# Layer norms whose sum and 1/std stay in PSUM, centred and scaled on VectorE, in a conditioned hybrid decoder layer on eight cores

## The diff under test

Mean and 1/std are no longer copied to SBUF and folded into one shift. The sum stays in bank 6 of PSUM, and ScalarE's Exp writes 1/std into bank 7, over the sum of squares. VectorE makes each slice in two instructions: `ln_center` (x minus sum/1024, operand in PSUM) and `ln_scale` (times 1/std, operand in PSUM, in place). GpSimd's addition and VectorE's `ln_shift` are gone; GpSimd keeps the sums, but for the last addition of the last tile, which TensorE takes over by one more matmul. Bank 6 and 7 belong to one tile until its last `ln_scale`: the next mean matmul waits for it (`v_ln`). Mean and msq are issued apart, after kd 1 and kd 2. The samples go third in `ORDER1`; their norm is done in two wide VectorE instructions and the mean and msq stand in the last tile at kd 0, those of the third 512 tile at kd 3. The rest of that tile's norm falls on the start of w_up, whose first six groups are reordered: tiles 0 and 1 for two f, then tile 2 and the samples. Two more blocks of w_out get a place of their own, where u was (`wo5`), loaded once w_in's last groups are done; so the ring moves two blocks ahead, and w_up's first two blocks are loaded before the sums instead of behind them.

```diff
-ORDER1 = [(0, 512), (512, 512), (1024, 512), (2048, 16), (1536, 512)]
+ORDER1 = [(0, 512), (512, 512), (2048, 16), (1024, 512), (1536, 512)]
...
-        for cb, h in ((1, 1), (2, 0), (2, 1), (3, 0), (3, 1)):
+        for cb, h in ((1, 1), (2, 0), (2, 1)):
...
-        up_order = lambda q: ([(f, t) for f in range(8) for t in (0, 1, 2, 4)] + [(f, 3) for f in range(8)] if q == 0
+        up_order = lambda q: ([(f, t) for f in range(2) for t in (0, 1)] + [(f, t) for f in range(2) for t in (2, 4)]
+                              + [(f, t) for f in range(2, 8) for t in (0, 1, 2, 4)] + [(f, 3) for f in range(8)] if q == 0
...
+            def ln_mean(L, p, order):
...
+                    pe.wait_ge(L["l_sum"], 7 * sums_before(order, p + 1) - (1 if (L is LN[1] and p == 5) else 0))
                 if p >= 1:
-                    pe.wait_ge(L["v_stat"], 4 * (p - 1) + 3)
+                    pe.wait_ge(L["v_ln"], 8 * p)
+                elif L is LN[1]:
+                    pe.wait_ge(LN[0]["v_ln"], 40)
+                pairs = [(ones, X1(kk, t0, n)) for kk in range(8)] if n == NS else [(ones, lacc[p % 2][:, 0:n])]
+                if L is LN[1] and p == 5:
+                    pe.wait_ge(v_res, 168)
+                    pairs.append((ones, X1(7, t0, n)))
+                mm(pe, pb[6][:, 0:n], pairs).then_inc(L["p_mean"], 1)
+            def ln_msq(L, p, order):
...
-                    if kd == 1 and p >= 1:
-                        ln_stats(LN[0], p - 1, ORDER1)
+                    if p in (1, 3) and kd == 1:
+                        ln_mean(LN[0], p // 2, ORDER1)
+                    if p in (1, 3) and kd == 2:
+                        ln_msq(LN[0], p // 2, ORDER1)
+                    if p == 4 and kd in (0, 3):
+                        ln_mean(LN[0], 2 + kd // 3, ORDER1)
+                        ln_msq(LN[0], 2 + kd // 3, ORDER1)
...
-                        pe.wait_ge(LN[0]["a_ln"], [16, 32, 48, 72, 56][t])
+                        pe.wait_ge(LN[0]["a_ln"], [16, 32, 56, 72, 40][t])
...
-                    if q == 0 and j == 1:
-                        ln_stats(LN[0], 4, ORDER1)
+                    if q == 0 and j == 5:
+                        ln_mean(LN[0], 4, ORDER1)
+                        ln_msq(LN[0], 4, ORDER1)
...
-                A(lrstd[p % 2][:, 0:n], lrstd[p % 2][:, 0:n], AF.Exp, scale=-0.5).then_inc(L["a_rstd"], 1)
+                A(pb[7][:, 0:n], lmsq[:, 0:n], AF.Exp, scale=-0.5).then_inc(L["a_rstd"], 1)
...
-                    if q == 0 and 5 <= j < 21 and j % 2 == 1:
-                        ln1_out(4, (j - 5) // 2)
+                    if q == 0 and 11 <= j < 27 and j % 2 == 1:
+                        ln1_out(4, (j - 11) // 2)
...
-            def ln_shift(L, p, order):
-                n = order[p][1]
-                dve.wait_ge(L["a_rstd"], 2 * p + 2)
-                if p >= 2:
-                    dve.wait_ge(L["l_ln"], 8 * (p - 1))
-                stt(lnmr[p % 2][:, 0:n], lmean[:, 0:n], -1.0, lrstd[p % 2][:, 0:n], ALU.mult, ALU.mult).then_inc(L["v_stat"], 1)
...
-                tt(lt1[j % 4][:, 0:n], X1(kk, t0, n), lrstd[p % 2][:, 0:n], ALU.mult).then_inc(L["v_ln"], 1)
+                stt(lt1[j % 4][:, 0:n], pb[6][:, 0:n], -1.0 / 1024, X1(kk, t0, n), ALU.mult, ALU.add).then_inc(L["v_c"], 1)
+
+            def ln_scale(L, p, kk, order):
+                n = order[p][1]
+                xn = lt1[(8 * p + kk) % 4][:, 0:n]
+                dve.wait_ge(L["v_c"], 8 * p + kk + 1)
+                dve.wait_ge(L["a_rstd"], 2 * p + 2)
+                tt(xn, xn, pb[7][:, 0:n], ALU.mult).then_inc(L["v_ln"], 1)
+
+            def ln_beside(L, p, kd, order):
+
+                if kd == 1:
+                    ln_moments(L, p, order)
+                if kd == 2:
+                    ln_center(L, p, 0, order)
+                    ln_center(L, p, 1, order)
+                    ln_var(L, p, order)
+                if kd == 3:
+                    ln_center(L, p, 2, order)
+                    ln_scale(L, p, 0, order)
+                    ln_scale(L, p, 1, order)
...
+                if kd == 7:
+                    ln_center(L, p, 7, order)
+                    ln_scale(L, p, 6, order)
+                    ln_scale(L, p, 7, order)
...
-                load_blocks(pool, b + 5, b + 8)
+                if kb < 3:
+                    load_blocks(pool, b + 5, b + 8)
+            load_blocks(pool, B_OUT[2, 1], B_OUT[2, 1] + 1)
+
+            pool.wait_ge(p_g, NI)
+            pool.wait_ge(p_h, NI)
+            pool.wait_ge(p_b, NI)
+            for i in (3, 4):
+                pool.dma_start(out=wo5[i], in_=wblk_d[D_OUT + i + 3].rearrange("p (k c) -> p k c", c=256)).then_inc(d_wo[i], 16)
+            load_blocks(pool, B_UP[0][0], B_UP[0][2])
...
-            def ln_add(L, p, kk, order):
-                n = order[p][1]
-                xn = lt1[(8 * p + kk) % 4][:, 0:n]
-                pool.wait_ge(L["v_stat"], 4 * p + 4)
-                pool.wait_ge(L["v_ln"], 8 * p + kk + 1)
-                pool.tensor_tensor(out=xn, in0=xn, in1=lnmr[p % 2][:, 0:n], op=ALU.add).then_inc(L["l_ln"], 1)
...
-            for p in range(5):
-                ln_tile(LN[0], p, ORDER1)
-            load_blocks(pool, B_UP[0][0], B_DN[0][0] + 1)
-            for kk in range(8):
-                ln_add(LN[0], 4, kk, ORDER1)
-            load_blocks(pool, B_DN[0][1], len(blocks))
+            for p in range(5):
+                for kd in range(8):
+                    ln_sum(LN[0], p, kd, ORDER1)
+            load_blocks(pool, B_UP[0][2], len(blocks))
```

More of the change, by code:

```diff
@@ L165, in build_program @@
         d_out = sem("d_out")
-        d_wo = [sem(f"d_wo{i}") for i in range(3)]
+        d_wo = [sem(f"d_wo{i}") for i in range(5)]
         d_x = [sem(f"d_x{i}") for i in range(7)]
@@ L182, in build_program @@
         mm_o, v_xs, v_dns = (sem(n) for n in ("mm_o", "v_xs", "v_dns"))
-        LN = [dict((n, sem(f"{n}{j}")) for n in ("v_x", "a_lsq", "p_mean", "p_msq", "v_stat", "a_rstd", "v_ln", "l_ln", "l_sum", "a_ln", "v_sv")) for j in range(2)]
+        LN = [dict((n, sem(f"{n}{j}")) for n in ("v_x", "a_lsq", "p_mean", "p_msq", "v_stat", "a_rstd", "v_c", "v_ln", "l_sum", "a_ln", "v_sv")) for j in range(2)]
         mm_up, a_rl, v_h, mm_dn, v_res = sem("mm_up"), sem("a_rl"), sem("v_h"), sem("mm_dn"), sem("v_res")
@@ L247, in build_program @@
         lacc = [dtf[:, i * 512:(i + 1) * 512] for i in range(2)]
-        lrstd = [Ub32[:, 3072 + i * 512:3584 + i * 512] for i in range(2)]
-        lnmr = [Ub32[:, 4096 + i * 512:4608 + i * 512] for i in range(2)]
+        sqt4 = small.bitcast(BF16)[:, 0:128].rearrange("p (k t) -> p k t", t=NS)
         lt1 = [Ub32[:, 5120 + i * 512:5632 + i * 512] for i in range(4)]
@@ L531, in ln_stats @@
                 else:
-                    pe.wait_ge(L["l_sum"], 7 * sums_before(order, p + 1))
+                    pe.wait_ge(L["l_sum"], 7 * sums_before(order, p + 1) - (1 if (L is LN[1] and p == 5) else 0))
                 if p >= 1:
-                    pe.wait_ge(L["v_stat"], 4 * (p - 1) + 3)
-                mm(pe, pb[6][:, 0:n], [(ones, X1(kk, t0, n)) for kk in range(8)] if n == NS else [(ones, lacc[p % 2][:, 0:n])]).then_inc(L["p_mean"], 1)
+                    pe.wait_ge(L["v_ln"], 8 * p)
[8 more added lines that the diff above has]
+                n = order[p][1]
                 pe.wait_ge(L["a_lsq"], 8 * (p + 1))
-                mm(pe, pb[7][:, 0:n], [(onesb[:], sqt2[:, kk, 0:n]) for kk in range(8)]).then_inc(L["p_msq"], 1)
+                sq = sqt4 if (L is LN[0] and n == NS) else sqt2
+                mm(pe, pb[7][:, 0:n], [(onesb[:], sq[:, kk, 0:n]) for kk in range(8)]).then_inc(L["p_msq"], 1)
             pe.wait_ge(v_ymc, NI)
@@ L814, in ln1_out @@
                     A(Vv[:, kk, t0:t0 + n], xn, AF.Identity, scale=A2[:, kk:kk + 1], bias=B2[:, kk:kk + 1]).then_inc(LN[0]["a_ln"], 1)
-            for p in range(5):
-                for kk in range(8):
-                    if p >= 1 and kk == 0:
-                        ln_rstd(LN[0], p - 1, ORDER1)
-                    ln_square(LN[0], p, kk, ORDER1)
-                    if p >= 1:
-                        ln1_out(p - 1, kk)
+            for kk in range(8):
+                ln_square(LN[0], 0, kk, ORDER1)
+            ln_rstd(LN[0], 0, ORDER1)
+            for kk in range(8):
+                ln_square(LN[0], 1, kk, ORDER1)
+                ln1_out(0, kk)
+            act.wait_ge(LN[0]["v_x"], 24)
+            A(sqt4, Xt[4], AF.Square).then_inc(LN[0]["a_lsq"], 8)
+            ln_rstd(LN[0], 1, ORDER1)
+            for kk in range(8):
+                ln_square(LN[0], 3, kk, ORDER1)
+                ln1_out(1, kk)
+            ln_rstd(LN[0], 2, ORDER1)
+            for kk in range(8):
+                ln1_out(2, kk)
+            ln_rstd(LN[0], 3, ORDER1)
+            for kk in range(8):
+                ln_square(LN[0], 4, kk, ORDER1)
+                ln1_out(3, kk)
             for q in range(4):
```

152 lines of the change are left out of this document (84 added, 68 removed).

## What the kernel has to compute

```python
def layer_norm(x, g, b):
    mu = jnp.mean(xf, axis=-1, keepdims=True)
    var = jnp.mean(jnp.square(xf - mu), axis=-1, keepdims=True)
    y = (xf - mu) * lax.rsqrt(var + LN_EPS) * g + b
...
    u = x * (1 + sc1) + sh1
    m, ... = mixer(u, ...)          # short-conv heads and a Mamba-2 scan, then concat(y_conv, y_ssm) @ w_out
    x = layer_norm(ALPHA * x + (1 + g1) * m, ln1_g, ln1_b)
    v = x * (1 + sc2) + sh2
    hid = jnp.square(jax.nn.relu(jnp.einsum('bld,df->blf', v, w_up)))
    x = layer_norm(ALPHA * x + (1 + g2) * jnp.einsum('blf,fd->bld', hid, w_down), ln2_g, ln2_b)
```

## Where the time went without the edit

| | us |
|---|---|
| three runs, median | 1385.23 |
| lowest and highest of them | 1379.62, 1386.05 |
| the profiled execution's own time | 1380.97 |
| its span on the slowest core (core 2) | 1379.4 |
| spans of the other cores | 1363.3 to 1378.7 |
| TensorE busy, of that span | 1139.9 (83%) |
| VectorE, ScalarE, GpSimd busy | 787.9, 586.8, 429.4 |

### One profiled run, no edit

The page is one execution under the profiler, slowest core; times in us unless marked ns, Lnnn a source line. Parts: engine busy times, 40 slices in busy tenths (PEclk is TensorE's granted clock), DMA queues, the critical chain, the costliest instruction groups (busy, mean ns, idle before and its releaser), DMA issues.

```text
span 1379.4 us, 23412 instructions; the slowest of 8 cores (1363.3 to 1379.4 us)
## 1 busy us (share of the span) xinstructions
PE 1139.9 (83%) x7530; PEld 577.6 (42%) x7530; DVE 787.9 (57%) x1206; ACT 586.8 (43%) x1091; POOL 429.4 (31%) x482
## 2 busy tenths in 40 slices
PE   0469969999958877878699678899999999999633
PEld 0134446666633333333244333344444444444322
DVE  2278856777756867778445723444444344435654
ACT  0245657778744544555325624400310320233444
POOL 1023247787731112111146531100000000004885
PEclk9979989999968889999899889999999999999866
DMA  9926550000055344342610022132121212210113
GB/s 159 288 45 118 100 99 2 2 2 2 2 89 154 90 128 110 90 122 92 195 69 1 32 52 40 26 56 42 31 47 31 47 32 34 44 32 3 61 62 123
DMA packets 24839, 94.94 MB, mean 69 GB/s; under 512 B 2944, under 2 KB 5760, under 8 KB 22928
## 3 DMA queue, kind: packets, MB, share of 16 engines
q0 software_dynamic: 11952, 45.13, 18.9%
q1 hardware_dynamic: 12768, 48.31, 10.3%
HBM read 120.69 MB, written 17.85 MB: 100 GB/s over the span
## 4 chain that ended last, share of the span: by engine, by line
PE 64%; DMA 10%; issue 8%; DVE 8%; ACT 6%; POOL 4%; DVEq 0%; ACTq 0%; SPq 0%; POOLq 0%
PE pb L43 55%; DMA s_wr<-wblk 4%; DMA s_stsc<-stsc 3%; DVE s_R L864 3%; ACT s_R L601 3%; POOL s_U L1357 2%; DVE s_R L856 2%; DMA s_R<-wada 2%; PE pb L430 2%; ACT s_dtb L601 1%; PE pb L397 1%; PE pb L390 1%; PE pb L399 1%; PE pb L426 1%; POOL s_dtb L1375 1%
## 5 line engine op out<-in xcount | busy, mean ns | idle before, releaser
L43 PE MATMUL pb<-s_R,s_wr 128*128 128x512 bf16 (+2 forms) x3024 | 537.6, 336 | 19.3 <-DVE s_R L856 10.9
L43 PE MATMUL pb<-s_U,s_wr 128*128 128x512 bf16 (+2 forms) x2016 | 356.8, 333 | 46.2 <-DVE s_R L864 14.9
L43 PEld LDWEIGHTS pb<-s_R,s_wr 128*128 128x128 bf16 x3024 | 255.1, 98 | 299.9 <-issue 31.5
L43 PEld LDWEIGHTS pb<-s_U,s_wr 128*128 128x128 bf16 x2016 | 177.2, 101 | 210.5 <-issue 89.5
L864 DVE SCALAR_TENSOR_TENSOR s_R<-pb,s_mod,s_R 128x512 f32<-128x512 f32 (+1 forms) x168 | 121.0, 723 | 169.7 <-PE pb L43 156.9
L601 ACT ACTIVATE s_U<-pb 128x512 f32<-128x512 f32 (+1 forms) x160 | 78.4, 511 | 308.7 <-PE pb L43 304.8
L601 ACT ACTIVATE s_R<-pb 128x512 f32<-128x512 f32 (+4 forms) x274 | 151.0, 585 | 101.2 <-PE pb L43 69.2
L856 DVE TENSOR_TENSOR s_R<-pb,s_U 128x512 bf16<-128x512 f32 (+1 forms) x160 | 91.4, 586 | 152.0 <-ACT s_U L601 151.8
L307 POOL DMA_DIRECT2D s_wr<-wblk x75 | 40.8, 550 | 420.3 <-PE pb L43 363.3
L1357 POOL TENSOR_TENSOR s_U<-s_U 128x512 f32<-128x512 f32 (+2 forms) x88 | 94.4, 1083 | 65.9 <-DVE s_U L856 65.9
L601 ACT ACTIVATE s_R<-s_U,s_vecs 128x512 f32<-128x512 f32 (+2 forms) x88 | 61.3, 697 | 119.7 <-POOL s_U L1357 119.4
(11 more groups left out here) (151 smaller groups left out, 980.9 us busy)
## 6 DMA issues: line engine op xcount, KB each, us to landing
s_wr<-wblk POOLq DMA_DIRECT2D x75, 512.0 KB, 7.7
...
s_R<-sts SPq DMA_DIRECT2D x16, 512.0 KB, 5.2
nss<-s_R SPq DMA_DIRECT2D x16, 512.0 KB, 2.6
...
```

The costliest lines, as they stand in the source:

```text
L43: last = pe.matmul(out, lhsT=l, rhs=m, start=(i == 0), stop=(i == len(pairs) - 1))
```

## Measured

New time over old: 0.9522, so faster.

The changed kernel takes 1318.03 us (median of 4 runs, 1315.6 to 1320.31) against 1385.51 for the kernel before in the same session (4 runs, 1379.62 to 1386.05): the ratio is 0.9522, 95% interval 0.9491 to 0.9553. The forecast was 1318. In some executions of any of these kernels the cores of one die run slower and the time is some per cent longer; every ratio leaves these out, the medians in us of the experiments hold them. The profiled execution took 1317.73, its span on the slowest core (core 6) is 1316.2 us; the other cores have 1293.2 to 1311 but for one of 1315.0.

What follows compares the result with a forecast made beforehand. GpSimd and its lock-step with VectorE were taken to bound the tail; w_out 18.8, start of w_up 15.4 and tail 30.7 sum to 64.9 us, giving 1316.1 or 1320.3; it said 1318, range 1304 to 1341.

Steps and rivals of the forecast that it cites:

- the base: Whole kernel: the time the gain is taken from, the profiled execution's 1380.97 us or the runs' median, 4.3 above it.
- the contended price: Tail: GpSimd's sums hold VectorE's centre and scale up to 1136 ns each; gain 44, time 1338; chance 0.13.
- The surcharge for PSUM: Tail: documented 62 extra cycles per PSUM source, estimated 65 ns, 5 us over 80 instructions, time 1323; prediction did not adopt it.
- the 0.6 at the samples: w_out: samples, now third, cannot start evictions until VectorE finishes the previous norm; TensorE loses 0.6 us.
- a margin of 8.7: w_out: 8.7 us spare before late x tiles, loading beside two w_up blocks, would delay evictions; loss taken as 0.
- The stop for ScalarE: Start of w_up: the fifth group waits for tile 3's late outputs, a TensorE stop of 3.5 us.
- the half clock behind it: Start of w_up: TensorE at 1.2 GHz after its stop, between 0 and 1.8 us, taken as 1.0.
- the ring: Norm beside w_up: eight turns of 3.45 us against 21.6 us of TensorE work; six banks cover all but 1.2 us.
- the 2.8 of half clock: Tail, last two tiles: TensorE at 1.2 GHz after idling costs 2.7 and 1.5 us; 2.8 of these 4.2 taken.
- VectorE is the bound: Tail: VectorE's 17.5 us of work per 512 tile sets the pace, 18.2 us a tile instead of 28.1.
- the 0.7 of stop: Tail, mean to fourth eviction: TensorE needs 6.2 us, VectorE only 5.6, so VectorE stops 0.7 us per tile.
- The slower rival: Nine mean matmuls: TensorE, in order, waits for the one sum bank, 7.2 us beyond count each; 1390 or more; chance 0.04.

## Review

### Why the prediction was right, point by point

- **The number.** That the median falls on 1318 is luck: the sum gave 1316.1 or 1320.3, by the base, and I took the middle. Of the sum's 64.9 us 63.2 came, of which the start, which the change leaves alone, took 1.9; the stages themselves gave 65.1.
- **What two new instructions cost.** Taken as 0.685 listed from rows that did something else in another stage; measured 680 and 679 in the tail. The eviction was the argument against the contended price, and it stayed where it was (744 before, 747 after). The experiment with SBUF operands shows a price of the kind that this rival would have charged, 900 and 1037 ns for its 1136, and that it depends on where the second operand lies. With it the kernel takes 1343 us; the rival said 1338. Its 1338 was too low by its own price: it takes 28.1 us for each of the three 512 tiles of before, which took 23.8, 28.1 and 24.2, so three tiles of 24.7 would have won 2 us and not 10.
- **The surcharge for PSUM** by which the table in the section on the TRN2 errata (the Trainium skill, VectorE: DVE Perf Modes) would add an estimated 5 us is not there: 680 ns against 0.68 us for two SBUF operands with GpSimd idle.
- **w_out.** 18.7 for 18.8: no wait is left at the means of the 512 tiles, 0.83 for the 0.6 at the samples. The x tiles: evictions start 14.7 us after the start of w_out instead of 14.3, so the two loads beside them cost 0.4 us of a margin of 8.7; taking 0 was right.
- **Start of w_up.** 14.3 for 15.4. The stop for ScalarE 3.68 (3.5), the half clock behind it 1.1 up to the mean and 0.5 in it (1.0), the ring 1.41 and 0.30 (1.2). Together these cost 1.3 us more than I took. What is off besides is the sentence that from 873 us on the kernel before runs at full clock and what is won arrives whole at 1240. Behind its last stop the granted clock was 0.56 from 873.1 to 877.0, some 1.7 us that the change also wins and that my sum leaves out; and on this core the samples' matmuls of the last w_down quarter ran at a lower clock, 8.23 us for 7.33 before, which takes 0.9 back. So the stage is near its forecast partly because errors of both signs met.
- **The tail.** 32.1 for 30.7. The wide tiles 18.2 and 18.3 (18.2). The third 16.1 and the fourth 13.3, together 29.4, where 15.8 and 10.6 make 26.4, or 29.2 if all the 2.8 of half clock, given for the last two tiles, is put there. The last part took 16.2, where the working (1328.1 to 1345.9) has 17.8 without any half clock: that is the term that was too large, and it makes the gain larger than forecast. Most of it is the end: from ScalarE's last output 5.2 us, not the 6.4 carried over from before. Here too the errors have both signs.
- **"VectorE is the bound"** in the tail is only half of it. The working had both parts, TensorE's 6.2 us and the 0.7 of stop, and so the right sum; the name was wrong. Taking 1.6 us from VectorE changed nothing, and only moving the mean and msq by a group as well shortened the wide tiles, by 0.7, without bringing the end forward. What set the tail before is shown by the SBUF variant only in part: without GpSimd's shift, and with all else on SBUF, 12 of the 32 us are won and none in the first wide tile, where the work only moves from one bound, GpSimd, to another, VectorE.
- **The slower rival** (one sum bank, held too long) would have needed each of nine means to stand 7.2 us longer than I count. The wait for the last scale is real, [1.66] and [3.36] on the wide tiles of the tail, but a second pair of banks takes only 0.2 us off each.

Not settled: why the half clock falls on some cores and not on others; some 2 to 3 us of every comparison of two cores hang on it, so differences of that size between two variants' traces are not shown.
